# Moving the unit matrix to GpSimd's queue, the norm weights behind the first piece of x, and turning chunk pairs later in the opening of a float32 two-block transformer kernel

### Which function is being tuned?

```python
h   = rmsnorm(x, ffn1_norm)                      # x: [256, 1024], weight: [1024]
x   = x + 0.5 * (silu(h @ w1) * (h @ w3)) @ w2   # w1, w3: [1024, 2816], w2: [2816, 1024]
...                                              # mixing layer, second feed-forward, second block
```

### Which lines change?

The load of the unit matrix moves from the head of SyncE's queue to the head of GpSimd's program, ahead of three memsets, the last of which writes the zeros of the fillers. The load of the norm weights is issued after the first piece of x, not before it. In TensorE's opening, six fillers stand ahead of the first transposes where eight did; the norm weights are turned after pair 0 of x, not before it; pair 1 is turned after the products of chunk 0, pair 2 after those of chunk 1 and pair 3 after those of chunk 3 (before: ahead of chunk 0, after chunk 0 and after chunk 2); and the two fillers behind pair 1 are gone.

```diff
--- before.py
+++ after.py
@@ -400,7 +400,6 @@
                     unit(None, r2[:, bass.ds(i * 2 - 2, 2), :], 2, (base + 1) % SLOTS, i * 3 + (base - 1))
                 unit(base + 3 * FI - 1, r2[:, 2 * FI - 2:2 * FI, :], 2)
 
-            sp.dma_start(cst[:, 0:P], a["c_small"][:, 0:P]).then_inc(ident_in, 16)
             ffn(U_FFN1, a["ffn1_w1"][0], 0, a["ffn1_w3"][0], 0, a["ffn1_w2"][0])
             w_in = w_cols(a["w_in"][0])
             def swap_rows(dst, src, done):
@@ -451,11 +450,12 @@
         @block.scalar
         def _(act):
 
-            act.dma_start(vec_rows[V_FFN1:V_FFN1 + DC, :], rows8(a["ffn1_norm"][0])).then_inc(gain_in, 16)
             for p in range(4):
                 cols = slice(p * UC, (p + 1) * UC)
                 act.dma_start(x[:, :, cols], a["x"][0].rearrange("(t p) n -> p t n", p=P)[:, :, cols]) \
                     .then_inc(x_in[p], 16)
+                if p == 0:
+                    act.dma_start(vec_rows[V_FFN1:V_FFN1 + DC, :], rows8(a["ffn1_norm"][0])).then_inc(gain_in, 16)
             act.wait_ge(const_set, 1)
             nc.scalar.activation(act_warm[:], ones[:, 0:1], ACT.Copy)
 
@@ -824,6 +824,7 @@
         @block.gpsimd
         def _(pool):
 
+            nc.gpsimd.dma_start(cst[:, 0:P], a["c_small"][:, 0:P]).then_inc(ident_in, 16)
             nc.gpsimd.memset(ones[:], 1.0).then_inc(const_set, 1)
             nc.gpsimd.memset(mean_h[:], 1.0 / P).then_inc(const_set, 1)
             nc.gpsimd.memset(zeros[:], 0.0).then_inc(const_set, 1)
@@ -1774,20 +1775,18 @@
 
             def opening_unit():
 
-                keep_warm(8)
+                keep_warm(6)
                 pe.wait_ge(ident_in, 16)
+                pe.wait_ge(x_in[0], 16)
+                turn_pair(0, 0)
                 pe.wait_ge(gain_in, 16)
                 nc.tensor.transpose(wk[:, 2, 0:DC], vec_rows[0:DC], ident[0:DC, 0:DC]).then_inc(gain_turned, 1)
-                pe.wait_ge(x_in[0], 16)
-                turn_pair(0, 0)
                 keep_warm(3)
-                pe.wait_ge(x_in[1], 16)
-                turn_pair(0, 1)
-                keep_warm(2)
                 for c in range(DC):
-                    if c in (1, 3):
-                        pe.wait_ge(x_in[c // 2 + 2], 16)
-                        turn_pair(0, c // 2 + 2)
+                    if c in (1, 2, 4):
+                        pair = (c + 2) // 2
+                        pe.wait_ge(x_in[pair], 16)
+                        turn_pair(0, pair)
                     pe.wait_ge(hi_first if c < 6 else hi_done, c // 2 + 1 if c < 6 else 1)
                     pe.wait_ge(xl_ready, c + 1)
                     for t in range(2):
```

### Where does the old version spend its time?

How to read it: one execution, slowest core, us unless ns; L and a number is a source line. 1 busy time by engine, 2 the same in 40 slices (tenths; PEclk the granted TensorE clock), 3 DMA queues, 4 the chain that set the end, 5 groups by cost and what they waited for, 6 DMA issues and landing times.

```text
span 855.3 us, 13838 instructions
## 1 busy us (share of the span) xinstructions
PE 844.1 (99%) x5335; PEld 740.8 (87%) x5335; DVE 645.0 (75%) x818; ACT 443.3 (52%) x571; POOL 87.3 (10%) x70
## 2 busy tenths in 40 slices
PE   8999999999999999999999999999999999999996
PEld 6888888888998888888888889889998988888895
DVE  5786765768957686776676888887766788898897
ACT  6555445445433644444544655466434555665663
POOL 1100000005450200000001200310003000000002
PEclk9999999999999999999999999999999999999999
DMA  8875566456843477666466663656546456456541
GB/s 255 312 247 192 190 200 199 157 187 193 244 154 116 135 244 269 192 225 212 156 196 154 174 183 110 182 138 157 179 148 197 148 165 219 156 188 217 183 172 49
DMA packets 119233, 158.10 MB, mean 185 GB/s; under 512 B 4572, under 2 KB 104332, under 8 KB 119068
## 3 DMA queue, kind: packets, MB, share of 16 engines
q1 hardware_dynamic: 116460, 150.93, 56.1%
q0 software_dynamic: 1488, 5.34, 1.7%
q10 hardware_dynamic: 1248, 1.32, 0.5%
HBM read 154.79 MB, written 1.07 MB: 182 GB/s over the span
## 4 chain that ended last, share of the span: by engine, by line
PE 98%; DMA 1%; DVE 1%; ACTq 0%; issue 0%; ACT 0%
PE wk L1742 29%; PE acc L1864 19%; PE wk L1711 19%; PE wk L1750 15%; PE acc L1841 6%; PE wk L2189 1%; PE acc L2159 1%; PE acc L2171 1%; PE acc L1758 1%; DMA x<-in_x 1%; PE acc L1877 1%; PE wk L2244 0%; PE wk L2246 0%; PE acc L1711 0%; PE acc L2207 0%; PE acc L2056 0%
## 5 line engine op out<-in xcount | busy, mean ns | idle before, releaser
L1742 PE MATMUL wk<-xhl,w_hi 128*128 128x512 f32 x1104 | 268.8, 391 | 0.0
L996 DVE TENSOR_TENSOR w_lo<-raw,w_hi 128x2048 fp32r<-128x2048 f32 x83 | 190.0, 2289 | 63.9 <-ACT w_hi L473 62.8
L1742 PEld LDWEIGHTS wk<-xhl,w_hi 128*128 128x128 f32 x1104 | 202.4, 188 | 39.0 <-issue 0.2
L473 ACT ACTIVATE w_hi<-raw 128x2048 fp32r<-128x2048 f32 x83 | 158.0, 1904 | 0.0
L1750 PEld LDWEIGHTS wk<-xhl,w_lo 128*128 128x128 f32 x1104 | 145.4, 191 | 7.9
L1750 PE MATMUL wk<-xhl,w_lo 128*128 128x256 f32 x1104 | 148.1, 283 | 0.0
L466 ACT ACTIVATE w_hi<-raw 128x2048 fp32r<-128x2048 f32 x53 | 100.8, 1909 | 48.0 <-PE wk L1711 33.5
L979 DVE TENSOR_TENSOR w_lo<-raw,w_hi 128x2048 fp32r<-128x2048 f32 x49 | 112.0, 2287 | 16.1 <-ACT w_hi L466 15.9
L1711 PE MATMUL wk<-xhl,w_hi 128*128 128x256 f32 x672 | 121.4, 287 | 0.0
L1864 PE MATMUL acc<-w_hi,hhl 128*128 128x512 f32 x480 | 119.4, 391 | 0.0
L1711 PEld LDWEIGHTS wk<-xhl,w_hi 128*128 128x128 f32 x672 | 102.3, 191 | 1.7 <-issue 0.7
(11 more groups left out here) (272 smaller groups left out, 961.9 us busy)
## 6 DMA issues: line engine op xcount, KB each, us to landing
raw<-in_ffn_w SPq DMA_DIRECT2D x65, 1024.0 KB, 5.4
raw<-in_w_in SPq DMA_DIRECT2D x26, 1024.0 KB, 6.9
raw<-in_w_ffn_in SPq DMA_DIRECT2D x22, 1024.0 KB, 5.1
raw<-in_w_ffn_out SPq DMA_DIRECT2D x11, 1024.0 KB, 4.9
raw<-in_w_out SPq DMA_DIRECT2D x8, 1024.0 KB, 4.9
arena<-bias_scratch POOLq DMA_DIRECT2D x4, 512.0 KB, 6.3
raw<-in_cmp_w_k SPq DMA_DIRECT2D x2, 1024.0 KB, 5.7
raw<-in_cmp_w_v SPq DMA_DIRECT2D x2, 1024.0 KB, 7.0
```

What stands on the lines that cost most here:

```text
L473: nc.scalar.activation(w_hi[:, s], raw[:, s], ACT.Copy).then_inc(hi_done, 1)
L996: nc.vector.tensor_tensor(w_lo[:, s], raw[:, s], w_hi[:, s].bitcast(F32), ALU.subtract) \
L1742: mm = nc.tensor.matmul(bank, wh[:, c, cols], xhl[:, c].rearrange("p n t -> p (n t)"), start=c == 0, stop=False, skip_group_check=True)
```

### How long did it take before?

| what | value |
|---|---|
| time, median of 3 runs | 857.37 us (857.07 to 858.73) |
| time of the profiled execution | 857.08 us |
| its span | 855.3 us |
| PE busy | 844.1 us (99%) |
| share of the chain that ended last: PE, DMA, DVE | 98%, 1%, 1% |
| granted clock, whole span | 0.998 |
| fillers of `keep_warm(8)` | start 1.49 us, together 3.50 us; their weight loads start 0.43 us apart |
| first transposes of x | 5.86 us |
| first product of unit 0 | 8.12 us |
| first product of unit 1 | 15.16 us |

### What did the forecast say?

TensorE was taken to bound the kernel (98% of the chain). First products 0.4 us earlier, 0.7 us less waiting and a 0.3 us stall were put together as 0.4 us saved, half taken back: 857.1 us, range 856.0 to 858.5 us.

### Faster or slower?

The edit hardly moved the run time (+0.3%).

The changed kernel takes 860.27 us (median of 9 runs, 858.95 to 861.09), the kernel before 857.2 us (median of 9, 857.07 to 858.73). The ratio is 1.003, with a 95% interval of 1.0022 to 1.0039: slower by about 3.1 us, where 857.1 us was forecast, in a range of 856.0 to 858.5 us.

What follows compares the result with a forecast made beforehand.

Steps and rivals of the forecast that it cites:

- the opening alone counts: Only the opening, up to unit 1's first product at 15.16 us, is touched; the TensorE-bound rest keeps the 0.4 us saved.
- piece 0 of x comes earlier: Opening: piece 0 of x is issued about 0.6 us earlier, so first products may start some 0.4 us earlier.
- one chunk less waits behind the third piece of x: Opening: six chunks, not seven, wait behind the third piece of x, 0.7 us less.
- chunk 2 stalls for 0.3 us: Opening: pair 1 is turned late, some 1.5 us against about 1.15 us of cover, so chunk 2 stalls some 0.3 us.
- The forecast's sum: Opening: first product at about 7.8 us, unit 1 at about 14.7 us, 0.4 us saved.
- the matrix lands between 3 and 6.6 us: Opening: the unit matrix, issued at 0.7 us on GpSimd's queue, lands between 3 and 6.6 us, around piece 0's arrival.
- the fillers start 0.5 us later: Opening: the fillers on TensorE start some 0.5 us later.
- The likeliest case takes half of the gain back: Opening: against the 0.4 us saved stand the unit matrix and later fillers; likeliest, half the gain is lost.
- a loss over 0.2%: Whole kernel: slower by over 0.2%, chance 0.08; it would need a clock that rises late as well.
- The stated worst case: Opening: matrix lands at 6.6 us, with chunk 2's stall unit 1 starts at 16.2 us; kernel takes 858.4 us.

### Why was the prediction wrong?

**The main cause of the measured outcome.** TensorE's clock stays at its lower level (1.2 GHz) far into the opening, and the changed kernel does real work in that time: a chunk's products take 0.85 + 0.43 us there in place of 0.47 + 0.23 us. With two fillers put back and nothing else, the clock was up at the first products (9.16 us) and the median fell from 860.27 to 859.0 us: at least 1.3 us of the loss of 3.1 us is the lower clock, more than any part of the change cost when it was added alone. In the profiled runs the lower clock has 1.9 of 4.0 us: the first transposes take 1.11 in place of 0.66 us, and from the first product to unit 1 the kernel takes 9.66 us, against 8.18 us with eight fillers. The slow work itself doubled, from 2.30 to 4.61 us between 9.63 and 14.24 us, but that is not its price: with the clock up TensorE waits there for pair 1, and the same stretch took 2.92 us in the kernel with eight fillers.

The other 1.8 us (by medians) are there with the clock up by the first product. The new turning order, added alone to the kernel before, cost 1.0 us (858.17 against 857.18 us): from the first product to unit 1 it takes 8.16 us in place of 7.20 us. The matrix on GpSimd's queue, added alone, cost about 0.6 us (857.78 us; the interval of its ratio, 0.9996 to 1.0015, includes no difference). The norm weights, turned behind the first transposes, held the first activation for 0.44 us in place of 0.10 us in the trace; no run undid that alone.

By which of its parts the change keeps the clock low stays open. Undone one at a time, the eight fillers gave back 1.3 us, the old order 2.2 us and the matrix on SyncE's queue 2.4 us, more in sum than was lost (by means 1.2, 1.9 and 2.0 of 2.6 us), so the parts work together. With eight fillers the clock was up by 9.16 us. With the matrix back on SyncE's queue it was still low until about 12.5 us in the profiled run. With the old order back it rose near 6.5 us in the profiled run, ahead of the first instruction that differs, so there the order is not the reason; the matrix happened to land at 5.89 us, not at 6.53 us. In the profiled run of the kernel before the clock rose during the fillers or right behind them, and TensorE then had transposes, more fillers and products in close order. In the changed kernel the fillers start 1.28 us later, are two fewer, are followed by 1.05 us of nothing, and three more fillers are followed by another wait ahead of the first product. The Trainium skill, "TensorE: Matmul & The Clock Gate", Part 1, puts it as "the default state is throttled, and activity releases the throttle"; the traces agree, as fillers 0.43 us apart at the start of each and the earlier rise with eight late ones show. The same part says that the number of slow matmuls varies from run to run of one kernel; here the kernel before turned its first four blocks in 0.66 us, and the kernel with the new order alone, the same up to there, in 1.13 us.

Point by point:

- **That the opening alone counts and TensorE keeps what is gained or lost there.** Right: from the start of unit 1 to the end the profiled runs of all eight kernels take 841.75 to 841.80 us.
- **That piece 0 of x comes earlier and the first products start 0.4 us earlier.** The piece was issued at 0.74 us, not 1.38 us, and with the matrix on SyncE's queue its transposes began at 4.74 us, not 5.86 us. But the first product came at 8.72 us there and at 9.63 us in the changed kernel, not at the 7.8 us of the forecast. In the one the first weight quarter landed at 6.67 us and ScalarE rounds that before it touches x; in the other the matrix held the transposes, and the norm weights, now turned behind them, held the activations until 8.12 us.
- **That one chunk less waits behind the third piece of x: 0.7 us saved.** The step is void: the third piece is not on the chain any more once pair 1 is turned behind chunk 0's products. Pair 2 was turned at 10.18 us with the new order alone, without a wait for x.
- **That chunk 2 stalls for 0.3 us.** Right in place and nearly in size (0.40 us of idle time with the order alone), with a second cause that was missed, the rounding of the weight quarter. Missed were the wait ahead of chunk 6, and above all that turning pair 1 ahead of the products had cost nothing, as TensorE was waiting there. The forecast's sum did not even hold its own stall: from 7.8 to 14.7 us it has 6.9 us, and eight chunks at 0.70 us and three pairs at 0.45 us take 6.95 us without any wait. With the order alone this stretch took 8.16 us. The forecast credited the order with a gain; measured, it costs 1.0 us.
- **That the matrix lands between 3 and 6.6 us.** Right: 6.53 us in the changed kernel, at the late end, 5.28 us after its issue began. By the Trainium skill, "DMA: Bandwidth & Descriptors", Anatomy of one DMA, a transfer by this path takes 2.0 us and its bytes at 436 GB/s, which for 64 KB would be an estimate of 2.15 us; the four kernels with the matrix on this queue, which load weights and x beside it, show 4.6 to 5.4 us, and the measurement decides.
- **That the fillers start 0.5 us later.** 1.28 us: the DMA instruction began at 1.25 us, where the first memset had begun at 0.73 us, and took 0.75 us.
- **The steps that failed.** "The likeliest case takes half of the gain back" left the clock without a price: a late clock was named only as what a loss over 0.2% would need, with a chance of 0.08, and measured it has at least 1.3 of the 3.1 us. That two fillers were taken away and the rest started later was known, and so was the spacing of 0.43 us, which shows the lower clock. The other failed step is the order, a gain of 0.7 us less a stall of 0.3 us in the forecast and a cost of 1.0 us by itself. The stated worst case, a late matrix and the stall of chunk 2 with unit 1 at 16.2 us, was too low too: with both, and with eight fillers that had the clock up by the first product, unit 1 started at 17.34 us, in the changed kernel's profiled run at 19.29 us. That the late matrix alone, under the old order, gave 16.26 us is a coincidence.

### What carries over to other kernels?

Fillers that raise TensorE's clock are part of the critical path: before moving anything ahead of what they need, or removing one, read from the spacing of equal matmuls when the clock rises, and price the work that would run at half rate. Work placed in a wait cost nothing here; moved "one step later, just in time" it stood in line with the products, and an in-order engine that feeds it added waits of its own. A load that the first real instruction needs belongs on the queue that lands it soonest, not on the one that looks idle. And where the times of one kernel fall into groups, look from which group each profile is before two of them are compared.

### What did the runs show of the hardware?

- The record of the granted clock can show full clock where matmuls run at half rate: 1.00 in the stretch from 10 to 12 us of the changed kernel, where two products take 0.85 us in place of 0.47 us.
- Times of one kernel can fall into groups: the changed kernel with the old order took 857.13 to 857.56 us in five runs and 858.62 to 859.33 us in the other five, and the kernel before at most 857.61 us in 24 of 31 runs and 858.21 to 858.88 us in 7. That the moment at which the clock rises makes the groups is argued from the profiles of different kernels, not shown for two runs of one.
- A 64 KB load on GpSimd's queue landed 4.6 to 5.4 us after its issue in the traces of the four kernels that have it there; the same load at the head of SyncE's queue landed in 1.9 to 2.0 us in three traces and in 3.2 us in the fourth, where the first piece of x was issued at the same moment.
